# Turned tiles and the recurrence's weights split in the keys' stage; six buffers for the gate's lights

## What was changed

The turned tiles get a place over the tokens' high part, which is read last by the keys' products, and raw buffers of their own, four tiles in flight. Tiles 0 to 3 are loaded in the keys' stage, behind light 8; tiles 0 and 1 and the recurrence's weights are split in its step 24 on ScalarE and VectorE. The lights go through six buffers, three of them (the key weights' buffers 3, 4 and 0) loaded ahead of step 22, and their products begin in step 23. The key's copy out of PSUM stands first in its step. In the next stage the attention weights are loaded right behind the first value weights. The ring's units follow the new places, so that their loads are issued three or four slots sooner.

```diff
@@ -862,12 +862,50 @@
 
 
 
+TURNED_STAGES = 4
+
+
+def load_turned(sp, k, dram, kt):
+
+    if kt >= TURNED_STAGES:
+        sp.wait_ge(k.zt["t_lo"], kt - TURNED_STAGES + 1)
+    sp.dma_start(k.ht_raw[:, kt, 1], dram["ht"][kt]).then_inc(k.ht_in[kt % TURNED_STAGES], 16)
+
+
+def high_turned(nc, act, k, kt):
+
+    act.wait_ge(k.ht_in[kt % TURNED_STAGES], 16 * (kt // TURNED_STAGES) + 16)
+    nc.scalar.activation(k.ht[:, kt, 0], k.ht_raw[:, kt, 1], ACT.Copy).then_inc(k.zt["t_hi"], 1)
+
+
+def low_turned(nc, dve, k, kt):
+
+    dve.wait_ge(k.zt["t_hi"], kt + 1)
+    nc.vector.tensor_tensor(k.ht[:, kt, 1], k.ht_raw[:, kt, 1], k.ht[:, kt, 0].bitcast(F32), ALU.subtract).then_inc(k.zt["t_lo"], 1)
+
+
+def high_shares(nc, act, k, s, t):
+
+    shares = k.share_raw[:].rearrange("p h (t n) -> p h t n", n=OWN)
+    nc.scalar.activation(k.share_hi[s][:, :, t], shares[:, :, t], ACT.Copy).then_inc(k.zt["s_hi"], 1)
+
+
+def low_shares(nc, dve, k, s, t):
+
+    shares = k.share_raw[:].rearrange("p h (t n) -> p h t n", n=OWN)
+    dve.wait_ge(k.zt["s_hi"], TT * s + t + 1)
+    nc.vector.tensor_tensor(k.share_lo[s][:, :, t], shares[:, :, t], k.share_hi[s][:, :, t].bitcast(F32), ALU.subtract).then_inc(k.zt["s_lo"], 1)
+
+
+
+
 KEY_STEPS = 4 * (HEAD_UNITS - GATE_UNITS)
 KEYS = 4
 ROTATED_AT = {2: 0, 4: 1, 6: 2, 9: 3, 13: 4, 17: 5, 21: 6, 24: 7}
 GATE_GROUPS = 2
 GATE_LIGHTS = 8 * GATE_GROUPS
-GATE_LIGHTS_AT = {24: range(0, 5), 25: range(5, 11), 26: range(11, GATE_LIGHTS)}
+GATE_LIGHTS_AT = {23: range(0, 2), 24: range(2, 7), 25: range(7, 12), 26: range(12, GATE_LIGHTS)}
+SPARE = (3, 4, 0)
 WIDE_KEYS = Wide(WIDE_GATES.groups, 3, (3, 3, 3, 3, 2, 2, 0, 0))
 assert WIDE_GATES.groups + WIDE_KEYS.groups == 4 * D // WIDE
 
@@ -887,13 +925,14 @@
         pt, own = sb("attention_weights", [P, SHARE]), sb("h_own_b", [P, KT, OWN])
         st, acc, bias, mrow = [sb(f"ada2_{s}b", [P, WIDE]) for s in range(3)], sb("mod2_acc_b", [P, WIDE]), sb("mod2_bias_b", [1, WIDE]), sb("mod2_row_b", [1, 512])
         qa, dan, S, R, T, M = k.da_query, k.da_gain, k.S, k.R, k.T, k.M
+        lights = [k.raw[s] for s in SPARE] + st
         qcos = rot
         flat = lambda t: t[:].rearrange("p a n -> p (a n)")
         heads_of = lambda t: t[:].rearrange("p (h n) -> p h n", n=OWN)
         own_places = lambda t: t[:, 0:OWN].rearrange("p (o n) -> p o n", o=1).to_broadcast([P, HEADS, OWN])
         names = ("const_in lam_in lam ready zero rotq qcos qtmp qblk key_out cos rot rtmp kr s mx nb e inv w pt ptr pt_out acc mod_sum m_read mod_stored bias_in at_in own l_used")
         z = {n: sem("p3_" + n) for n in names.split()}
-        s_a = [sem(f"p3_ada2_in{s}") for s in range(len(st))]
+        s_a, s_l = ([sem(f"p3_{n}{s}") for s in range(w)] for n, w in (("ada2_in", len(st)), ("light_in", len(lights))))
         block = ctx.enter_context(nc.Block())
         CONSTS = 16 * 4
         STEPS = max(ROTATED_AT) + 3
@@ -903,6 +942,9 @@
             def load_wide(b):
                 for i in wide.at(b):
                     wide.load(sp, dram, z, st, s_a, bias, z["bias_in"], i)
+
+            def load_gate_light(l):
+                sp.dma_start(lights[l % len(lights)][:], dram["w_light"][QUERY_GROUPS + l // 8, :, l % 8 * LIGHT:(l % 8 + 1) * LIGHT]).then_inc(s_l[l % len(lights)], 16)
 
             for dst, src in ((perm, dram["rope_perm"]), (cos, dram["rope_cos"]), (sin, dram["rope_sin"]), (dup, dram["twice_identity"][:, 0:OWN])):
                 sp.dma_start(dst[:], src).then_inc(z["const_in"], 16)
@@ -916,13 +958,21 @@
                 if q % 2 == 0:
                     load_half(sp, k, dram, half_of(n, q // 2) + 4)
                 load_wide(b + 1)
-            for l in range(GATE_LIGHTS):
-                i = KT * wide.groups + l
-                if l < len(st):
-                    sp.wait_ge(z["acc"], 17 * wide.groups)
-                else:
-                    sp.wait_ge(z["l_used"], l - len(st) + 1)
-                sp.dma_start(st[i % len(st)][:], dram["w_light"][QUERY_GROUPS + l // 8, :, l % 8 * LIGHT:(l % 8 + 1) * LIGHT]).then_inc(s_a[i % len(st)], 16)
+                if b == KEY_STEPS - 3:
+                    sp.wait_ge(kz["used"], len(HALVES) - 2)
+                    for l in range(len(SPARE)):
+                        load_gate_light(l)
+            sp.wait_ge(z["acc"], 17 * wide.groups)
+            for l in range(len(SPARE), GATE_LIGHTS):
+                if l >= len(lights):
+                    sp.wait_ge(z["l_used"], l - len(lights) + 1)
+                load_gate_light(l)
+                if l == len(lights) + 2:
+
+                    sp.wait_ge(z["own"], 1)
+                    sp.wait_ge(kz["used"], len(HALVES))
+                    for kt in range(TURNED_STAGES):
+                        load_turned(sp, k, dram, kt)
             sp.wait_ge(z["at_in"], 16 * HEADS)
             sp.wait_ge(z["pt_out"], 16 * HEADS)
             sp.wait_ge(z["mod_stored"], 16 * 2 * wide.groups)
@@ -992,14 +1042,20 @@
                 if b == 0:
                     act.wait_ge(z["lam"], 1)
                     a(lame[:], lams[:], ACT.Exp).then_inc(z["lam"], 1)
+                if q == 3 and n < HEAD_UNITS:
+                    take_key(n - 2 * HEADS)
+                if b == KEY_STEPS:
+                    act.wait_ge(z["at_in"], 16 * HEADS)
+                    high_turned(nc, act, k, 0)
+                    for t in range(TT):
+                        high_shares(nc, act, k, 0, t)
+                    high_turned(nc, act, k, 1)
                 if b - 1 in ROTATED_AT:
                     exponentials(ROTATED_AT[b - 1])
                 if b - 2 in ROTATED_AT:
                     keep_weights(ROTATED_AT[b - 2])
                 for j, half in wide.summed_at(b):
                     mod2_row(j, half)
-                if q == 3 and n < HEAD_UNITS:
-                    take_key(n - 2 * HEADS)
                 for l in GATE_LIGHTS_AT.get(b, ()):
                     if l % 8 == 7:
                         gate_rows(l // 8)
@@ -1067,6 +1123,11 @@
                     sines(ROTATED_AT[b])
                 for i in wide.at(b):
                     wide.product(nc, dve, k, z, st, s_a, acc, bias, z["bias_in"], i)
+                if b == KEY_STEPS:
+                    low_turned(nc, dve, k, 0)
+                    for t in range(TT):
+                        low_shares(nc, dve, k, 0, t)
+                    low_turned(nc, dve, k, 1)
 
         @block.tensor
         def _(pe):
@@ -1101,15 +1162,14 @@
                 mm(M[0:1, :], k.ones[:, 0:1], acc[:, half * 512:(half + 1) * 512], start=True, stop=True).then_inc(z["mod_sum"], 1)
 
             def gate_light(l):
-                i = KT * wide.groups + l
-                pe.wait_ge(s_a[i % len(st)], 16 * (i // len(st)) + 16)
+                pe.wait_ge(s_l[l % len(lights)], 16 * (l // len(lights)) + 16)
                 if l == 0:
                     pe.wait_ge(z["own"], 1)
                 if l % 8 == 0:
                     pe.wait_ge(z["m_read"], 2 * wide.groups + l // 8)
                 for t in range(2):
                     kt, side = 2 * (l % 8) + t, slice(t * OWN, (t + 1) * OWN)
-                    last = mm(M[side, :], own[:, kt], st[i % len(st)][:, t * 512:(t + 1) * 512], start=kt < 2, stop=kt >= KT - 2)
+                    last = mm(M[side, :], own[:, kt], lights[l % len(lights)][:, t * 512:(t + 1) * 512], start=kt < 2, stop=kt >= KT - 2)
                 last.then_inc(z["l_used"], 1)
 
             for b in range(STEPS):
@@ -1135,6 +1195,7 @@
 
 SLOTS = 2 * KT
 VALUE_STAGES = 4
+TURNED_OFFSET = 2 * 4 * HEADS * SHARE
 
 
 def weighted_sums(nc, k, dram):
@@ -1143,53 +1204,45 @@
         sb = lambda n, s, d=F32: ctx.enter_context(nc.sbuf_tensor(n, s, d))
         sem = lambda n: k.semaphore(nc, n)
         ht, mix = k.ht, k.mix
-        raw = [sb(f"turned_raw{s}", [P, TOK]) for s in range(2)]
-        hi, lo = ([sb(f"{n}_{w}", [P, HEADS, TT, OWN], F32R) for w in ("recurrence", "attention")] for n in ("high", "low"))
+        for n, part in (("high", k.share_hi), ("low", k.share_lo)):
+            part.append(sb(f"{n}_attention", [P, HEADS, TT, OWN], F32R))
+        hi, lo = k.share_hi, k.share_lo
         zs, w = [sb(f"weighted{s}", [P, HEADS * OWN]) for s in range(4)], [sb(f"value_weights{s}", [P, HW]) for s in range(VALUE_STAGES)]
         rows, dup, hgn = sb("value_rows", [P, HW]), sb("twice_identity3", [P, OWN]), sb("hg_norm_g", [P, HEADS])
         sq, rs = sb("hg_squares", [P, HEADS * OWN]), sb("hg_rstd", [P, HEADS * OWN])
-        shares = k.share_raw[:].rearrange("p h (t n) -> p h t n", n=OWN)
         Z = [k.psum_a[:, s * 512:(s + 1) * 512] for s in range(2)]
         acc = k.psum_a[:, 1024:2048]
         R, U, E = (k.psum_b[:, s * 512:(s + 1) * 512] for s in range(3))
         heads_of = lambda t: t.rearrange("p (h n) -> p h n", n=OWN)
-        names = "dup_in part gate t_hi t_lo s_hi s_lo pt_in done out used rows fold sq ss ln rs mul mix"
```

(52 more changed lines are left out.)

## The program it belongs to

```python
parts = jnp.split(h @ w_in[l], IN_SPLITS, axis=-1)      # recurrence: q, f_fwd, f_bwd, i, g; attention: q, k, v
...
out = (jnp.einsum('bhtk,bhkv->bhtv', qc * jnp.exp(cum), state)
       + jnp.einsum('bhts,bhsv->bhtv', scores, vc))      # recurrence: weights times the values i
return merge_heads(o * jax.nn.silu(split_heads(g.astype(F32), HG_HEADS)))   # the gate g
...
p1 = jax.nn.softmax(jnp.einsum('bhqd,bhkd->bhqk', q1, k1) * scale, axis=-1)
p2 = jax.nn.softmax(jnp.einsum('bhqd,bhkd->bhqk', q2, k2) * scale, axis=-1)
return jnp.einsum('bhqk,bhkv->bhqv', p1 - lam * p2, v)
...
x = x + g1 * (jnp.concatenate([hg_lat, da_lat], axis=-1) @ w_out[l])
```

## Where the time went without the edit

| | |
|---|---|
| time, median of three runs | 1469.7 us (1463.37 to 1487.07) |
| profiled execution, its own time | 1466.15 us |
| its span, slowest core | 1464.2 us (cores 1448.3 to 1464.2) |
| TensorE matmul busy | 906.1 us (62%) |
| VectorE, ScalarE, GpSimd busy | 773.9, 299.5, 438.8 us |
| DMA | 371.44 MB, mean 254 GB/s |

### One profiled run, no edit

How to read it: one execution, slowest core, us unless ns; L and a number is a source line. 1 busy time by engine, 2 the same in 40 slices (tenths; PEclk the granted TensorE clock), 3 DMA queues, 4 the chain that set the end, 5 groups by cost and what they waited for, 6 DMA issues and landing times. The chain is left out here.

```text
span 1464.2 us, 14233 instructions; the slowest of 8 cores (1448.3 to 1464.2 us)
## 1 busy us (share of the span) xinstructions
PE 906.1 (62%) x4506; PEld 615.1 (42%) x4506; DVE 773.9 (53%) x1013; ACT 299.5 (20%) x482; POOL 438.8 (30%) x414
## 2 busy tenths in 40 slices
PE   1588679998998986889859899987810000000005
PEld 0144457766676765676517688732300000000001
DVE  4342336757665844665303210012488998777786
ACT  4211424434444321221113221111100000000001
POOL 0000145246413531211100000000247877655660
PEclk9577888887999899999888999987755555555555
DMA  8997497877786716674465556789999999999994
GB/s 278 329 343 245 129 281 211 275 222 201 226 260 216 236 49 190 235 226 156 153 216 163 166 171 231 241 267 348 335 336 342 332 342 338 342 341 336 343 332 164
DMA packets 82297, 371.44 MB, mean 254 GB/s; under 512 B 10264, under 2 KB 17240, under 8 KB 56688
## 3 DMA queue, kind: packets, MB, share of 16 engines
q1 hardware_dynamic: 60304, 228.41, 49.3%
q0 software_dynamic: 18432, 134.23, 26.8%
q10 hardware_dynamic: 3488, 7.90, 1.4%
HBM read 360.51 MB, written 9.99 MB: 253 GB/s over the span
## 5 line engine op out<-in xcount | busy, mean ns | idle before, releaser
L1465 POOL DMA_INDIRECT ring<-in_u,expert x64 | 119.3, 1865 | 368.5 <-DVE expert L1675 325.0
L1585 PE MATMUL p_rows<-x_own,twice_identity 64*64 64x512 f32 x8 | 7.8, 1081 | 355.3 <-DVE h L1717 355.3
L142 PE MATMUL p_unit<-h_hi,unit_high 128*128 128x512 f32 x384 | 174.6, 455 | 11.2 <-DVE h_lo L369 6.1
L1682 DVE SCALAR_TENSOR_TENSOR mod_scale<-ring,h 128x2048 f32<-128x2048 f32 x64 | 146.8, 2293 | 31.9 <-DMA ring<-in_u,expert 26.9
L143 PE MATMUL p_unit<-h_lo,unit_high 128*128 128x512 f32 x384 | 161.9, 422 | 0.0
L144 PE MATMUL p_unit<-h_hi,unit_low 128*128 128x512 f32 x384 | 161.1, 419 | 0.0
L1585 PEld LDWEIGHTS p_rows<-x_own,twice_identity 64*64 64x64 f32 x8 | 1.1, 202 | 360.8 <-issue 360.8
L1465 POOL DMA_INDIRECT ring<-in_v,expert x64 | 131.1, 2048 | 65.7 <-DVE mod_gate L1717 26.4
L199 DVE SCALAR_TENSOR_TENSOR mod_acc<-ada,c_act,mod_acc 128x1024 f32<-128x1024 f32 x75 | 109.7, 1463 | 24.5 <-DMA ada<-in_w_ada 21.1
L121 DVE TENSOR_TENSOR unit_low<-unit_raw,unit_high 128x1024 fp32r<-128x1024 f32 x48 | 64.2, 1339 | 97.5 <-ACT unit_high L113 97.5
L142 PEld LDWEIGHTS p_unit<-h_hi,unit_high 128*128 128x128 f32 x384 | 80.5, 210 | 69.7 <-issue 55.1
(11 more groups left out here) (306 smaller groups left out, 1755.7 us busy)
## 6 DMA issues: line engine op xcount, KB each, us to landing
ada<-in_w_ada SPq DMA_DIRECT2D x80, 512.0 KB, 8.4
ada_stage<-in_w_ada SPq DMA_DIRECT2D x32, 1024.0 KB, 16.2
unit_raw<-in_w_head SPq DMA_DIRECT2D x48, 512.0 KB, 8.8
light<-in_w_light SPq DMA_DIRECT2D x32, 512.0 KB, 8.1
value_weights<-in_w_iv SPq DMA_DIRECT2D x32, 512.0 KB, 5.4
ring<-in_w_out SPq DMA_DIRECT2D x16, 1024.0 KB, 8.3
ring<-in_w_query SPq DMA_DIRECT2D x16, 1024.0 KB, 32.7
ada_0b<-in_w_ada SPq DMA_DIRECT2D x16, 512.0 KB, 4.9
```

The costliest lines, as they stand in the source:

```text
L142: mm(dst, hi[:, w], tok(k.h_hi, kt), start=kt == 0, stop=False)
L1465: nc.gpsimd.indirect_dma_start(ring[row_place(n)][:], None, dram[table], bass.IndirectOffsetOnAxis(expert[:, pick:pick + 1], 0)).then_inc( ...
L1682: v.scalar_tensor_tensor(products[:], ring[row_place(pick)][:], 1.0, h2[:], ALU.mult, ALU.mult, accum_out=pre[:, pick:pick + 1]).then_inc( ...
```

## A guess before measuring

The prediction took TensorE as the engine everything waits for where the change acts. Its terms, 7.7 + 2.5 + 5 + 4 = 19 us off 1469.7, gave 1450.5 us, range 1440 to 1462.

## On the chip

Faster: a run takes 1.4% less time than it did.

The changed kernel took 1442.54 us (median of four runs, 1439.58 to 1450.33) against 1468.24 us before; the ratio is 0.9856, with a 95% interval of 0.9825 to 0.9888, so 1.1 to 1.8% faster. The ratio is taken from executions in the chip's faster state alone, which leaves out the one of 1487.07 us, so it is not the quotient of the two medians. The profiled execution took 1441.8 us, with a span of 1439.9 us on its slowest core, which is core 5 as before.

A forecast was written before the change was run, and what follows sets the result against it.

The forecast's parts named there:

- The seam: Where the keys' stage ends and the weighted sums begin: TensorE's 10.05 us stop shrinks to about 2.3 us, saving 7.7 us.
- The lights: Gate products in the keys' stage: six buffers and an earlier start shorten waits of 3.5 and 4.4 us, counted as 4 us.
- strongest way to a slower kernel: Last steps of the keys' stage: ScalarE waits for tile 0, the last head's exponential comes some 15 us late, giving 1474 us.
- Six buffers: Light loads in the keys' stage: with an earlier start they help against waits at two of three buffers, together 4 us.
- The weighted sums: Ahead of the values' product: a 5.81 us stop and up to 2 us of low clock go, 5 of 8 us counted.
- The clock behind the seam: First ten microseconds behind the gap, TensorE's clock at 0.67: a short gap saves about 2.5 us.
- The discount for the weights standing ahead of tile 4: Load queue of the weighted sums: attention weights ahead of tile 4, beside four value loads, so only 5 of 8 us counted.
- The ring's earlier loads: Output stage, bound by transfers with 12 units nearly in anyway: somewhat earlier loads give 0 to 2 us, counted as 0.

## Looking back

### Why the prediction was right in its total, and where its steps missed

The forecast was 1450.5 us, 19 us faster; measured were 1442.5 us and a ratio of 0.9856, which is 21 us off 1468.2 us. The total held. The main cause of the gain is that transfers which TensorE waited for are now issued earlier and into more buffers: its idle time between the keys' last product and the output stage fell from 31.7 to 16.7 us, and with the stops its slow stretches shrank, so that the same products took 197.8 us in place of 204.9. Between marks that all eight cores have, 6.6 us came off the lights (the gate's products, one 512 KB load each), 7.3 us off the seam between the keys' stage and the weighted sums, 8.2 us off the weighted sums and 1.2 us off the output stage.

- **The seam: 7.7 us were expected, 7.3 came.** The stop of 10.05 us, with the load issued 2.2 us into it, gave the size. But the forecast credited the load and the splits alike. With the tiles loaded early and split only in the next stage, the seam was 7.0 us: the early load is worth 3.6 us and the early split 3.7 us. That 3.7 us is paid back at the lights, which end 32.5 us behind the keys without the early split and 36.2 us with it. Lights and seam together take 39.5 us either way; what the early split leaves is 1.5 us in the weighted sums, 175.0 against 176.5 us, whose first products then run at a higher clock.
- **The lights: 4 us were expected, 6.6 came, and the step behind it was wrong.** The forecast subtracted a little for ScalarE and VectorE stopping ahead of the last head's softmax. What stopped TensorE was another consumer of the same queue: the first gate group's rows are copied out of PSUM by ScalarE behind those splits, and light 8 needs the bank. TensorE stood 10.5 us. With the split moved behind that copy the lights ended 31.7 us after the keys, 4.5 us sooner, and TensorE then waited 4.85 us for a light's transfer. So the near hit is in part luck: the lights could give 11.1 us (42.8 to 31.7), and a stop that the forecast did not have took 4.5 of them. The forecast's strongest way to a slower kernel had named the right wait, ScalarE's for tile 0, but put its cost at the softmax and at some 15 us. ScalarE's exponential of the last head ran at 742.0 and TensorE used its result at 749.7, where before it had done so at 750.5, so TensorE never waited for the softmax.
- **Six buffers were undervalued.** With three buffers for the lights, none loaded early, and all else changed the kernel took 1457.2 us (ratio 0.9948), and the lights ended 12.0 us later. The buffers also decide when the tiles can be asked for, since in the queue of loads the tiles stand behind light 8: with three buffers ScalarE had tile 0 at 744.1, with six at 734.4 on the slowest cores. The forecast took the 7.9 us of waits at two of the three buffers and halved them; the third had 2.6 us more, and the products at low clock in this stretch were put at nothing: TensorE's busy time between the keys and the last light fell by 3.8 us for the same products. The change also put the key's copy first in its step and began the lights a step sooner; no run took these two back, and a wait of 2.80 us for that copy is gone with them.
- **The weighted sums: 5 of 8 us were counted, besides 2.5 us for the clock behind the seam; the stretch, which holds both, gave 8.2. The cause was half wrong.** The 8 us were a stop of 5.81 us and up to 2 us of low clock behind it. The forecast laid the stop to two things, the attention weights' loads ahead of the tiles in the queue and two shallow buffers, and the change moved both. With the weights' loads put back to slot 4 and four tile buffers kept the stretch stayed at 175.0 us; with two tile buffers it took 189.7 us with early weights and 188.7 us with late ones. Depth is the cause, with the early load of tiles 2 and 3 that it allows, and it took no room: a tile's raw values lie where its low part will be. The discount for the weights standing ahead of tile 4 was unneeded. Depth is worth more than the 8.2 us, since the earlier start of the sums needs it: with two buffers and late weights, both as before, seam and sums together took 192.0 us against 193.8 before the change.
- **The clock behind the seam: 2.5 us were expected, 1.3 came in the mean of the cores.** The first two slots and the gates' fold, the products that turn the gate rows, took 12.6 us at a granted clock of 0.78 before and 11.5 us at 0.85 after, on the slowest core. The short seam was there, but the clock still dropped on five of the eight cores and stayed at 1.00 on three. The new stop of 10.5 us, 14 us ahead of the seam, does not decide it alone: with the split moved behind the gate rows three of eight cores still dropped. What does decide it stays open.
- **The ring's earlier loads: counted as 0 to 2 us, 1.2 came** from the first output product to the first gather. No run separated them from the rest, and with three light buffers, the ring loaded just as early, that stretch took 77.2 us against 77.5 before the change, so the 1.2 us is not shown to be theirs.

Two rows of the kernel before that the forecast passed over, the third light buffer and the wait for the key's copy:

```profile
L1112 PE MATMUL p_m<-ada_2b,h_own_b 128*64 128x512 f32 x20 | 6.6, 739 | 2.6 <-DMA ada_2b<-in_w_light 2.6
```

```profile
726.09 2.05 PE L1081 MATMUL p_r<-da_key,rope_perm 128*128 128x512 f32 x2 [2.80 <-ACTq L960]
```

How TensorE's stop of 5.81 us ahead of a product with the value weights comes about is seen on ScalarE and the load queue of the kernel before:

```profile
800.72 3.69 SPq L1189 DMA_DIRECT2D shares_raw<-kept_pt  x8
804.51 1.32 SPq L1167 DMA_DIRECT2D turned_raw<-kept_ht  x1
```

```profile
812.71 0.84 ACT L1203 ACTIVATE turned_parts<-turned_raw 128x768 fp32r<-128x768 f32 x1 [12.85 <-DMA turned_raw<-kept_ht]
```

The tile issued at 804.51 landed at 812.7, and ScalarE had waited 12.85 us for it, with the copy that the values' product needed behind it. The page "TensorE: Matmul & The Clock Gate" of the Trainium skill (section "Architectural detail: the array is 16× 32×32, not 1× 128×128") states that ScalarE's and VectorE's queues are strictly first in, first out, while TensorE's queue can draw weight loads ahead. This case's traces agree for ScalarE, with the 12.85 us here and with the copy of the gate rows behind tile 0 in the changed kernel.

What stays open: whether moving the split behind the gate rows makes the kernel faster by the 5 us that the marks show. The mean span over the cores in the timed executions is lower by 3.7 us, 1428.0 against 1431.7 us, but its timed ratio, 0.9857 (0.981 to 0.9905), is that of the change.

### What to carry to other kernels

Work moved ahead into an engine that executes in order must be priced by everything that stands behind it there, the small copies that free a PSUM bank above all: here a 0.6 us copy behind an early split held TensorE for 10.5 us and gave back the 3.7 us that the split had won at the seam. Before reordering loads, deepen their buffers: with four tiles in flight two orders of the loads took the same 175.0 us, with two tiles neither order came under 188 us in the mean of the cores. Where cores drift by several microseconds before the change, compare distances between marks on all cores beside the timed ratio.

### What the runs showed of the hardware

TensorE's clock fell after the idle time, and not only in it. On the slowest core of the changed kernel it stood at 0.60 over the 11 us that hold the stop of 10.5 us and at 0.78 over the busy 10.9 us behind it, rose to 1.00 in the seam, where TensorE did nothing, and dropped again once the products were running: behind the first (0.47 us) those that began up to 758.6 us took 0.39 or 0.40 us, those from 759.0 to 761.6 us took 0.63 us, and those from 762.7 us on 0.39 us again. Three of the eight cores had such a stop (8.7 to 10.4 us) and the same seam without this second drop: their first 11.5 us of weighted sums were at 1.00.

A stop and a full DMA went together: in the 11 us in which TensorE did 0.49 us of work the core's 16 DMA engines were at 0.97, moving 315 GB/s. Not all of a stop is to be had where the transfers behind it fill the same time: with the stop cut to 2.09 us the DMA engines were at 1.00 over the matching 11 us and the lights ended 4.5 us sooner, not 8.4.
